# Output projection of each conv tile moved behind the first block of the next tile's input projection

**Profiler page.** One profiled execution on the slowest core, in us unless ns is written; L12 is line 12 of the kernel. 1 busy time (PEld: TensorE's weight loads), 2 busy tenths in 40 slices (PEclk: granted clock), 3 DMA queues, 4 the chain that ended last, 5 costly groups with the idle time before them and its releaser, 6 DMA issues.

```text
span 3118.2 us, 54435 instructions; the slowest of 8 cores (3114.3 to 3118.2 us)
## 1 busy us (share of the span) xinstructions
PE 3055.5 (98%) x18808; PEld 1689.6 (54%) x18808; DVE 1877.4 (60%) x2902; ACT 1187.4 (38%) x1824; POOL 529.0 (17%) x726
## 2 busy tenths in 40 slices
PE   6999999999999999999999999998999999999998
PEld 2454444555455545555777777664555545554556
DVE  3666666662486258614466665667775587548744
ACT  2343333440344044402455454556442354224421
POOL 0000000000000000002666666673000000000000
PEclk9999999999999999999999999999999999999999
DMA  9343131554256435543101010141635566444523
GB/s 195 112 115 115 61 133 50 104 128 100 51 129 173 89 56 135 150 110 113 22 17 30 15 31 14 23 116 35 130 76 132 117 98 154 132 109 88 149 71 73
DMA packets 68168, 292.32 MB, mean 94 GB/s; under 512 B 10304, under 2 KB 43968, under 8 KB 48704
## 3 DMA queue, kind: packets, MB, share of 16 engines
q0 software_dynamic: 16224, 124.26, 22.6%
q1 hardware_dynamic: 49968, 147.35, 14.8%
q10 hardware_dynamic: 1712, 17.23, 1.4%
HBM read 329.93 MB, written 81.58 MB: 132 GB/s over the span
## 4 chain that ended last, share of the span: by engine, by line
PE 94%; DVE 2%; ACT 1%; issue 1%; DMA 1%; POOL 0%; another core or an unknown queue 0%; DVEq 0%; ACTq 0%; SPq 0%; POOLq 0%
PE bank L922 19%; PE bank L930 19%; PE bank L952 16%; PE bank L836 11%; PE bank L1131 10%; PE bank L1138 5%; PE bank L850 4%; PE bank L1007 3%; PE bank L1163 2%; PE bank L1189 2%; PE bank L1078 1%; DMA vecs_sb<-vecs 1%; PE bank L812 0%; PE bank L797 0%; DVE C_hn L1707 0%
## 5 line engine op out<-in xcount | busy, mean ns | idle before, releaser
L922 PE MATMUL bank<-F_xn,F_w 128*128 128x458 bf16 (+2 forms) x3168 | 677.2, 357 | 5.5 <-DVE F_t L1749 3.7
L930 PE MATMUL bank<-F_xn,F_w 128*128 128x456 bf16 (+2 forms) x3168 | 676.1, 357 | 0.0
L952 PE MATMUL bank<-F_a,F_wd 128*128 128x456 bf16 (+2 forms) x2640 | 512.3, 355 | 0.0
L922 PEld LDWEIGHTS bank<-F_xn,F_w 128*128 128x128 bf16 x3168 | 309.1, 98 | 311.1 <-issue 14.2
L930 PEld LDWEIGHTS bank<-F_xn,F_w 128*128 128x128 bf16 x3168 | 310.0, 98 | 301.4
L1396 ACT ACTIVATE F_t<-F_t 128x456 f32<-128x456 f32 x378 | 220.2, 582 | 597.3 <-DVE F_t L1749 597.1
L952 PEld LDWEIGHTS bank<-F_a,F_wd 128*128 128x128 bf16 x2640 | 257.2, 97 | 250.3
L1788 DVE TENSOR_TENSOR F_a<-bank,F_t 128x456 bf16<-128x456 f32 x378 | 238.7, 631 | 224.4 <-ACT F_t L1396 222.0
L1131 PE MATMUL bank<-C_hn,C_w 128*128 128x512 bf16 x1536 | 360.7, 379 | 2.3 <-DVE C_kt L1932 2.3
L836 PE MATMUL bank<-A_xn,A_wci 128*128 128x458 bf16 (+2 forms) x1728 | 343.6, 358 | 3.5 <-DVE A_xn L1637 3.0
L445 POOL DMA_DIRECT2D F_w<-ffn_up x66 | 35.0, 531 | 1633.9 <-PE bank L930 1440.5
(11 more groups left out here) (143 smaller groups left out, 2615.6 us busy)
## 6 DMA issues: line engine op xcount, KB each, us to landing
F_w<-ffn_up POOLq DMA_DIRECT2D x66, 1024.0 KB, 9.2
F_wd<-ffn_down POOLq DMA_DIRECT2D x24, 1408.0 KB, 11.8
F_x<-x_d SPq DMA_DIRECT2D x15, 1832.0 KB, 8.0
x_d<-A_x ACTq DMA_DIRECT2D x9, 1832.0 KB, 5.8
x_d<-F_x SPq DMA_DIRECT2D x9, 1832.0 KB, 9.6
A_x<-x_tiles SPq DMA_DIRECT2D x8, 1832.0 KB, 11.3
x_d<-D_xs SPq DMA_DIRECT2D x6, 1832.0 KB, 6.7
C_w<-attn_qkv POOLq DMA_DIRECT2D x12, 768.0 KB, 7.8
```

Source lines behind the costliest of these rows:

```text
L922: mm = e.matmul(bank[cu % 2][:, 0:n + 2], lhsT=w[:, c, q * 128:(q + 1) * 128], rhs=b["xn"][:, c, m0:m0 + n + 2], start=(c == 0), stop=(c = ...
L930: mm = e.matmul(bank[UB[cu % 3]][:, 0:n], lhsT=w[:, c, (2 + q) * 128:(3 + q) * 128], rhs=b["xn"][:, c, 1 + m0:1 + m0 + n], start=(c == 0), ...
L952: mm = e.matmul(bank[DB[u % 3]][:, 0:n], lhsT=b["wd"][wn % 2][:, c, q * 128:(q + 1) * 128], rhs=b["a"][:, c, m0:m0 + n], start=(c == 0), s ...
```

**Starting point.**

- time, median of 3 (lowest to highest): 3120.8 us (3119.14 to 3146.54)
- profiled execution: time / span of the slowest core: 3120.02 us / 3118.2 us
- spans of the 8 cores: 3114.3 to 3118.2 us
- granted TensorE clock, mean of each core: 0.996 to 0.997
- busy over the span: TensorE, VectorE, ScalarE, GpSimd: 98%, 60%, 38%, 17%
- chain that ended last: TensorE, VectorE, ScalarE: 94%, 2%, 1%
- share of that chain: input projection (L836), output projection (L850): 11%, 4%

**Computes.**

```python
def short_conv_mixer(xn, w_in, conv_w, w_out):
    b_g, c_g, h = jnp.split(xn @ w_in, 3, axis=-1)
    return (b_g * dwconv3(c_g * h, conv_w)) @ w_out
...
h = rmsnorm(x, norm_w[0, 0])
x = x + short_conv_mixer(h, conv_in[0], conv_w[0], conv_out[0])
h = rmsnorm(x, norm_w[0, 1])      # the input of the first conv-FFN
```

**Patch.** TensorE's order in stage A becomes: first block of tile t, output projection of tile t-1, blocks two to eight of tile t; the last tile's output projection stands alone at the end. The sum of the next tile's squares moves from the end of the tile to block four (block seven in the first tile), and the sum for the new x to block five. Chunk 0 of A_y has two places, taken in turn, and A_h has two buffers. ScalarE squares the new x in two halves; the squares of the next tile follow the first half and stand ahead of the store of x and of the second block's copy. VectorE does the eight additions between its first and second block, and the norms of the new x in blocks five to eight; blocks six to eight (chunks 5, 6, 7) of a norm fall to the first block and the additions of the tile after. The sums of squares remain matmuls with ones. The diff, cut to its core:

```diff
-        A_ends = at(17728, "A_ends", [128, KC, 2], BF16)
-        A_xn = ring(67648, 2, 7328, "A_xn", [128, KC, AW], BF16)
-        A_h = at(149984, "A_h", [128, KC, AW], BF16)
-        A_y = at(157312, "A_y", [128, KC, AW], BF16)
+        A_ends = at(183360, "A_ends", [128, KC, 2], BF16)
+        A_xn = ring(66912, 2, 7328, "A_xn", [128, KC, AW], BF16)
+        A_h = [at(149248, "A_h0", [128, KC, AW], BF16), at(221920, "A_h1", [128, KC, AW], BF16)]
+        A_y = at(156576, "A_y", [128, KC + 1, AW - 2], BF16)
-        a_sq2, a_st2, a_ln2, a_rs2, a_h, a_ho = (sem("A_" + n) for n in ("sq2", "st2", "ln2", "rs2", "h", "h_out"))
+        a_sq2, a_st2, a_ln2, a_rs2, a_h = (sem("A_" + n) for n in ("sq2", "st2", "ln2", "rs2", "h"))
+        a_ho = [sem(f"A_h{i}_out") for i in range(2)]
...
+        def a_hi(i):
+            return 0 if i == NA - 1 else (i + 1) % 2
+
         def a_hn(i):
-            return packed(A_h, a_sz[i])
+            return packed(A_h[a_hi(i)], a_sz[i])
+
+        def wait_h_out(e, i):
+            e.wait_ge(a_ho[a_hi(i)], 16 * sum(a_hi(j) == a_hi(i) for j in range(i + 1)))
+
+        def a_y(ti, c):
+            return A_y[:, KC if c == 0 and ti % 2 else c, 0:a_sz[ti]]
...
-            e.wait_ge(a_sq2, i + 1)
-            e.wait_ge(a_ln, min(i + 2, NA))
-            if i == NA - 1:
+            e.wait_ge(a_sq2, 2 * i + (2 if i < NA - 1 else 1))
+            e.wait_ge(a_ln, min(i + 3, NA))
+            if i >= NA - 2:
                 e.wait_ge(a_ln2, i)
             for c in range(KC):
                 mm = e.matmul(bank[7][:, 0:a_sz[i]], lhsT=ones[:, :], rhs=a_hn(i)[:, c, :], start=(c == 0), stop=(c == KC - 1))
@@ -804,8 +815,8 @@
                 else:
                     e.wait_ge(a_sq, i + 2)
                     e.wait_ge(a_ln, i)
-                if i >= 2:
-                    e.wait_ge(a_ln2, i - 1)
+                if i >= 3:
+                    e.wait_ge(a_ln2, i - 2)
                 for c in range(KC):
                     if i == 0:
                         e.wait_ge(a_sq, 1 + c // 4)
@@ -817,27 +828,27 @@
                 n, j = u // 3, u % 3
                 e.wait_ge((a_ce, a_zd, a_yd)[j], n + 1)
 
-            stats(0)
-            for ti in range(NA):
-                T = a_sz[ti]
-                W = T + 2
-                for q in range(24):
-                    if ti and q == 9:
+            def project(ti, k):
+                W = a_sz[ti] + 2
+                if ti == 0 and k in (0, 1, 2, 4, 6):
+                    e.wait_ge(a_wci[(0, 1, 2, 2, 3, 3, 4, 4)[k]], 16)
+                for j in range(3):
+                    if ti and (k, j) == (4, 0):
                         pe_A_stats2(e, ti - 1)
-                    u = 24 * ti + q
-                    k, j = q // 3, q % 3
-                    if ti == 0 and j == 0 and k in (0, 1, 2, 4, 6):
-                        e.wait_ge(a_wci[(0, 1, 2, 2, 3, 3, 4, 4)[k]], 16)
+                    if ti + 1 < NA and (k, j) == ((3, 0) if ti else (6, 0)):
+                        stats(ti + 1)
+                    u = 24 * ti + 3 * k + j
                     if u >= 5:
                         proj_bank_free(u - 5)
                     for c in range(KC):
-                        if q == 0:
+                        if k == 0 and j == 0:
                             e.wait_ge(a_xn, 8 * ti + c + 1)
                         mm = e.matmul(bank[u % 5][:, 0:W], lhsT=A_wci[:, k, c, j * 128:(j + 1) * 128], rhs=A_xn[ti % 2][:, c, 0:W],
                                       start=(c == 0), stop=(c == KC - 1))
                     mm.then_inc(a_pj, 1)
-                if ti + 1 < NA:
-                    stats(ti + 1)
+
+            def output(ti):
+                T = a_sz[ti]
                 if ti == 0:
                     e.wait_ge(a_wco, 16)
                 for oc in range(KC):
@@ -847,9 +858,18 @@
                     for c in range(KC):
                         if oc == 0:
                             e.wait_ge(a_yd, 8 * ti + c + 1)
-                        mm = e.matmul(bank[5 + v % 2][:, 0:T], lhsT=A_wco[:, c, oc * 128:(oc + 1) * 128], rhs=A_y[:, c, 0:T],
+                        mm = e.matmul(bank[5 + v % 2][:, 0:T], lhsT=A_wco[:, c, oc * 128:(oc + 1) * 128], rhs=a_y(ti, c),
                                       start=(c == 0), stop=(c == KC - 1))
                     mm.then_inc(a_op, 1)
+
+            stats(0)
+            for ti in range(NA):
+                project(ti, 0)
+                if ti:
+                    output(ti - 1)
+                for k in range(1, KC):
+                    project(ti, k)
+            output(NA - 1)
...
-        def act_A_sq2(e, i):
-            e.wait_ge(a_rd, 8 * i + 8)
-            if i:
-                e.wait_ge(a_ho, 16 * i)
-            e.activation(out=a_hn(i), in_=A_x[i % 3][:, :, 1:a_sz[i] + 1], func=AF.Square).then_inc(a_sq2, 1)
+        def act_A_sq2(e, i, h):
+            if h != 1 and i >= 2:
+                wait_h_out(e, i - 1 if i == NA - 1 else i - 2)
+            e.wait_ge(a_rd, 8 * i + (4 if h == 0 else 8))
+            lo, hi = ((0, 4), (4, 8), (0, 8))[h]
+            e.activation(out=a_hn(i)[:, lo:hi, :], in_=A_x[i % 3][:, lo:hi, 1:a_sz[i] + 1], func=AF.Square).then_inc(a_sq2, 1)
...
-                if ti:
-                    store(ti - 1)
                 T = a_sz[ti]
 
...
                 for k in range(KC):
                     copy_c(k)
+                    if ti and k == 1:
+                        act_A_sq2(e, ti - 1, 1)
+                    if ti and k == 3 and ti + 1 < NA:
+                        fin(ti + 1)
                     tap(k)
+                    if ti and k == 3:
+                        act_A_fin2(e, ti - 1)
                     if ti == 2:
                         if k == 0:
                             e.wait_ge(c_bias, 16)
                         e.activation(out=A_eb[:, 3 * k:3 * k + 3, :], in_=A_bias[:, 3 * k:3 * k + 3, :], func=AF.Exp).then_inc(c_eb, 1)
                     if ti and k == 0:
-                        act_A_sq2(e, ti - 1)
-                    if ti and k == 2:
-                        act_A_fin2(e, ti - 1)
-                    if k == 3 and ti + 1 < NA:
-                        sq(ti + 1)
-                if ti + 1 < NA:
-                    fin(ti + 1)
+                        act_A_sq2(e, ti - 1, 0)
+                        if ti + 1 < NA:
+                            sq(ti + 1)
+                        store(ti - 1)
+                    if ti == 0 and k == 3:
+                        sq(1)
+                    if ti == 0 and k == 5:
+                        fin(1)
+            wait_h_out(e, NA - 3)
             store(NA - 1)
...
+            def add(i, oc):
+                T = a_sz[i]
+                x = A_x[i % 3][:, oc, 1:T + 1]
+                e.wait_ge(a_op, 8 * i + oc + 1)
+                e.tensor_tensor(out=x, in0=bank[5 + (8 * i + oc) % 2][:, 0:T], in1=x, op=ALU.add).then_inc(a_rd, 1)
+
...
-                    if k == 0 and ti:
+                    if k == 0 and ti >= 2:
+                        e.wait_ge(a_op, 8 * (ti - 1))
+                    if k == 1 and ti:
                         e.wait_ge(a_op, 8 * ti)
                     e.wait_ge(a_pj, 3 * n + 3)
                     e.wait_ge(a_t2, n + 1)
-                    e.tensor_tensor(out=A_y[:, k, 0:T], in0=bank[(3 * n + 2) % 5][:, 1:T + 1], in1=t[:, 0:T], op=ALU.mult).then_inc(a_yd, 1)
-                for k in range(KC):
-                    gate(k)
-
-                    if ti and 3 <= k < 7:
-                        dve_A_norm2(e, ti - 1, (2 * k - 6,))
-                    conv(k)
-                    if ti and 3 <= k < 7:
-                        dve_A_norm2(e, ti - 1, (2 * k - 5,))
-                for oc in range(KC):
-                    if ti + 1 < NA:
-                        apply(ti + 1, oc)
-                    e.wait_ge(a_op, 8 * ti + oc + 1)
-                    e.tensor_tensor(out=xw[:, oc, 1:T + 1], in0=bank[5 + (8 * ti + oc) % 2][:, 0:T], in1=xw[:, oc, 1:T + 1],
-                                    op=ALU.add).then_inc(a_rd, 1)
+                    e.tensor_tensor(out=a_y(ti, k), in0=bank[(3 * n + 2) % 5][:, 1:T + 1], in1=t[:, 0:T], op=ALU.mult).then_inc(a_yd, 1)
+                second = ti >= 2
+                nxt = ti + 1 < NA
+                gate(0)
+                if second:
+                    dve_A_norm2(e, ti - 2, (5,))
+                conv(0)
+                if ti:
+                    for oc in range(KC):
+                        add(ti - 1, oc)
+                        if second and oc < 2:
+                            dve_A_norm2(e, ti - 2, (6 + oc,))
+                if ti == 4:
+
+                    e.wait_ge(c_ebo, 16)
+                    e.memset(FB[0]["xn"][:, :, 0:1], 0.0).then_inc(FB[0]["s_halo"], 1)
+                if ti == 5:
+                    e.wait_ge(a_end, 1)
+                    e.tensor_copy(out=FB[0]["xn"][:, :, m_sz[0] + 1:m_sz[0] + 2], in_=A_ends[:, :, 0:1]).then_inc(FB[0]["s_halo"], 1)
+                gate(1)
```

(87 more changed lines are left out.)

**Effect.** Run time went down by 0.8%.

| | before | changed |
|---|---|---|
| executions | 20 | 20 |
| median (lowest) of all | 3146.6 us (3119.1) | 3120.3 us (3119.1) |
| undisturbed executions | 18: two at 3119 to 3121, sixteen at 3145 to 3148 | 16: all at 3119.1 to 3122.2 |
| ratio, undisturbed | | 0.992, 95% interval 0.9906 to 0.9934 |
| profiled execution: time / slowest span | 3120.0 / 3118.2 us | 3120.7 / 3118.5 us |

The three times of before on which the prediction was made were 3119, 3121 and 3147 us; seventeen more showed that the level near 3146 us is its usual one.

A forecast was written before the change was run, and what follows sets the result against it. TensorE was taken to bound stage A, with later stages unchanged. From 3120.8 us, 7.4 us won in the first tile and 4 us lost in tiles three to eight gave 3117, rounded up to 3118 us, range 3111 to 3133.

The forecast's parts named there:

- the gain of 3 us: Whole kernel: 7.4 us won in the first tile against 4 us lost later, 3120.8 to 3117 us, rounded up to 3118.
- the slow start: Stage A, first tile: 64 output-projection matmuls take 15.33 us after the pause, 12.6 in a steady tile; 2.7 us to win.
- The gain in the first tile: Stage A: 24 matmuls fill 4.7 us of the 6.33 us weight wait, and 2.7 us of slowed matmuls go; at most 7.4.
- The loss in the steady tiles: Stage A, tiles three to eight: late x delays block two's copy, stalling TensorE about 0.7 us per tile, some 4 us.
- The feared way to 3142 us: Stage A: x lands 4 us later in six tiles, all reaching TensorE, 24 us more; no chance of its own given.

**Why the prediction held, and which of its steps did not.**

**The outcome.** The prediction was 3118 us in a range of 3111 to 3133, with 0.95 on a change within 1%. Measured were 3120.3 us and a ratio of 0.992, both inside. But the gain of 3 us that it worked out is not the gain that was measured: against the usual execution of the kernel before, 3146.6 us, it is 26 us. That the forecast held is in part luck. Its base of 3120.8 us was the median of three times, two of which happened to lie at the kernel's rare level, and that is the level at which the changed kernel ran each time; and the 27 us that it left out come to 0.9% of the time, just inside its 1%.

**The main cause.** In the first tile TensorE waits 4.5 to 6.6 us for the output projection's weights. All eight cores restart together some 71 to 73 us into the span, first at half clock; about 10 us later, in the one execution at the usual level that was profiled, a pair of neighbouring cores dropped to a granted clock of 0.81 and kept it for some 160 us: 600 matmuls in 140 us instead of 723, spans of 3146 us instead of 3118. In 22 of 24 further executions of the kernel before one to three pairs had such spans, at a mean clock of 0.986 to 0.988. The change takes the pause away, and with it the drop. Filling the pause of the kernel before with 32 idle matmuls, all else untouched, gave 3119 us in all six undisturbed executions and no such pair among 34, where the kernel before had 47 among 124. The changed kernel had none among 72; putting the pause back into it brought such pairs back, 4 among 30, and times of 3151 to 3154 us in three of five executions. That the pause is what opens the way to the drop is shown; why the drop follows it on some pairs and not on others, and why less often in the changed order than in the old one, is open.

The Trainium skill, "TensorE: Matmul & The Clock Gate", Part 1, tells of a peak-current limiter that takes a whole die to 13/16 of the clock within about 5 to 20 us once three or more of its cores run dense matmuls, and holds it while the load lasts. By that rule 0.81 is this limiter's level, and the trace agrees in the level (13/16 is 0.8125) and the delay of about 10 us. In the executions counted here it does not agree in the rest: two neighbouring cores fell and not the die, they were released after some 160 us under the same load, and with the pause filled or taken away all eight cores kept a mean of 0.997 to 0.998.

**The step that failed: what the pause costs.** The prediction priced the slow start at 2.7 us, from 15.33 against 12.6 us for the 64 matmuls behind the pause. That term was right for the execution it was read from: on the same core the 64 matmuls of the changed kernel take 12.48 us. It left out the 27 us, of which that profile shows nothing. What did show it was the highest of the three times, 3146.5 us, over 0.8% above the other two. The prediction took the median as the level of before and gave the odd one no cause.

**The gain in the first tile** was put at 7.4 us. On one core (core 3 in both profiles) the output projection began at 72.2 us instead of 73.4, with 4.7 us of work already done ahead of it, and was 2.85 us shorter: 8.7 us, 0.6 of it from an earlier start of the core. What would remain of the wait for the weights was put at 1.6 us; 0 to 0.7 us by core were measured.

**The loss in the steady tiles** was put at 4 us, 0.7 us in each of six tiles: the next x would land 21.3 us into the tile, the copy of the second block be done near 25.7 us, and TensorE want its bank near 25.0 us. The terms named for the copy (9.5 us to the free buffer, 11.3 us of load, 3.2 us of squares, 0.55 us of copy) add up to 24.6 us, or about 25.4 us with the two DMA issues between them, not to 25.7. The mechanism was right: ScalarE turns to the squares of the next x some 4 us after its load was issued, where the kernel before did so 35 us after (issue at 232.3, squares at 267.6 us); it waits for it, up to 9.5 us, and TensorE for the copy behind it. With the load issued ahead of the store of the normed tile these waits of TensorE fell from 12.3 to 1.1 us, summed over the cores, which shows it. The size was off: 0 to 4.4 us by core, in none to three tiles. On one core a wait of 2.2 us also let the clock fall to its lower level (0.50 to 0.56 from 148 to 151 us), and the 16 matmuls behind it took 4.8 us instead of 3.1, about 1.7 us more. Missed was a second loss, on all cores: 4.0 us in seven tiles, because the third chunk of the output projection needs the first chunk's bank back, and VectorE adds that chunk to x only when it is through with the whole first block (addition done at 128.47 us, TensorE idle for 0.40 us before its matmul at 128.62). The tile whose first block has no norm of an earlier tile ahead of it or in it shows no such wait; that moving these norms would end it was not tested. With 0.3 us more for the last tile, where the output projection waits 1.6 us for its input instead of 1.3, that makes 4.3 to 8.6 us by core where 4 were expected. So the two profiled executions end level at their slowest cores, 3118.2 and 3118.5 us, and the mean core gains 1.6 us. The feared way to 3142 us, four us in each of six tiles, did not come: the load took 12.3 us in the median, one more than before (each on its slowest core).

**What to carry to other kernels.**

When one of three timings stands 1% off, ask which executions are the usual ones before pricing a change against the best: here the profile showed the rare good case, and the spans and clocks of every core settled it at once. A short idle stretch of TensorE that all cores share may cost far more than its length, here 27 us for some 5, so look for it first, and fill it with work that is due anyway; whether it must be shared by all cores was not tested. And when an order is turned to fill one gap, check what frees the buffers of the next loads and banks: on the slowest core all of the gain visible in the traces was handed back there (spans of 3118.2 and 3118.5 us).

**What the runs showed of the hardware.**

A pause of 4.5 to 6.6 us at 66 to 73 us into the span was followed, on one pair of neighbouring cores of the profiled execution, by a clock of 0.81 from about 81 to about 241 us, after a return to 1.00 in between. The longer spans came in pairs (cores 0 and 1, 2 and 3, 4 and 5, 6 and 7), each some 27 to 30 us longer at a mean clock of 0.986 to 0.988; in the 24 undisturbed executions of the kernel before timed beside the experiments it was one pair of a die in 24 cases and both pairs in 5. In the changed kernel, seven to ten waits of 0.4 to 2 us per core between 125 and 500 us left the clock at 1.00 on seven of the eight cores; on the eighth, one of 2.2 us was followed by 0.50 for some 3 us.
